# Reading an expert's gate and up weights with eight consecutive rows to a partition

## The chip, the cores and the metric

The kernel runs on one core of a Trainium2 chip. The metric is the device time of one execution in microseconds (us). Changes of under about 0.2% can't be told from no change here.

## The reference, cut to what matters

One inference step of a two-layer decoder trunk, for 256 prompt tokens and 64 sample tokens (320 in all), in float32. Each layer is a mixer (retention and block-sparse attention in layer 0, a state space scan in layer 1) and a mixture of experts. The experts are what the change touches; `t` holds the normed tokens, 320 x 1024:

```
h = silu(einsum('nd,edf->nef', t, w_g)) * einsum('nd,edf->nef', t, w_u)
h = h * gate[..., None]
out = einsum('nef,efd->nd', h, w_d)
```

There are 16 experts, w_g and w_u are (16, 1024, 512), w_d is (16, 512, 1024) for each layer, and `gate` is zero but for two experts of each token. The sum over d runs over 1024 rows of w_g and w_u. In which order these rows are taken doesn't matter, as long as the token's elements are taken in the same order.

## The kernel before, in words

The kernel writes each engine's program by hand, with semaphores between them. The parts of a layer follow one another; in each layer the mixture of experts is `moe_pe`, `moe_act`, `moe_dve`, `moe_pool` on the engines and `expert_piece` and `experts_sp` on the queue of SyncE (SP).

Routing. TensorE makes the router's logits (L1181), and turns the normed tokens, which lie as 8 blocks of 128 features by 320 tokens (`xnT`), into rows of tokens: 24 transposes in six groups, through two banks in turn (L1189). ScalarE copies each group into `xn_tok` (L1212). VectorE works out the route in a long chain of small steps (`route_dve`); in its middle TensorE counts with two kinds of matmul (L1195). Then GpSimd scatters the rows of `xn_tok` into slots in memory, sorted by expert (`x_slots`, L1659), and if no ordinary expert has over 64 tokens and no wide one over 96, the engines take the branch `few_*`, else the branch `experts_*`. In the profiled execution both layers take `few_*`.

The loop over experts (`few_pe`). An expert has two or three strips of 32 token slots: three for the first four positions, two for the other twelve. For each expert ScalarE loads its token rows from memory (L1523), TensorE transposes them (L1452) into `x_in`, features on the partitions. `gate_up` (L1466) multiplies a strip with the gate and up weights: 8 blocks k of 128 features, 4 matmuls each. Then come the transposed hidden values (L1475), `down` (L1486), and stores of the result rows (L1546). In one turn e of the loop TensorE does the first strip of `gate_up(e)`, the transposes, all of `down(e-1)` and the other strips of `gate_up(e)`.

The weights come through a ring of six slots of 2 MB: gate, up and down for an even and for an odd expert. SP issues them in order. For expert `at` it waits until `gate_up` of expert `at-2` is done, issues gate and up, waits until `down` of `at-2` is done, and issues down (`experts_sp`). So the loads run up to two experts ahead. The weights of the first two experts of a layer are issued before the loop; those of the other 14 in it. A slot is filled by `load_slot` (L227): row k*128 + p of a matrix goes to partition p as its k-th run. A gate or up matrix has rows of 512 float32, so each partition gets eight runs of 2 KB; a down matrix has rows of 1024, so four runs of 4 KB.

Of the kernel before, what the change touches and what calls it, by code (L numbers as in the profile page):

```python
# [19 lines left out]
P = 128  # L20
D_MODEL, SEQ, DEC_BATCH, DEC_SEQ, PAST_LEN, PAGE = 1024, 256, 8, 8, 2048, 128
KC = D_MODEL // P
# [10 lines left out]
N_EXPERTS, EXPERT_FF, MOE_GROUPS = 16, 512, 4  # L33
# [97 lines left out]
def build(nc, d):  # L131

    with ExitStack() as ctx:
        def sb(name, shape, dt=F32):
            return ctx.enter_context(nc.sbuf_tensor(name, shape, dt))
# [3 lines left out]
        def sem(name):  # L139
            if name not in sems:  # L140
                sems[name] = ctx.enter_context(nc.semaphore(name))
            return sems[name]


        ring = sb("ring", [P, N_SLOTS, SLOT])
        hT = sb("hT", [P, KC, NT])
        xnT = sb("xnT", [P, KC, NTP])
        catT = sb("catT", [P, 12, NT])
        arena = sb("arena", [P, 17100])
        ident = sb("ident", [P, P])  # L150
# [22 lines left out]
        def part(off, *shape, of=arena):  # L173

            n = int(np.prod(shape))
            v = of[:, off:off + n]
            names = "abcd"[:len(shape)]
            return v.rearrange(f"p ({' '.join(names)}) -> p {' '.join(names)}", **dict(zip(names[1:], shape[1:])))
# [44 lines left out]
        def load_slot(sp, s, src, cols=None):  # L223

            k = src.shape[0] // P
            dst = ring[:, s, 0:k * src.shape[1]].rearrange("p (k n) -> p k n", k=k)
            sp.dma_start(dst, src.rearrange("(k p) n -> p k n", p=P)).then_inc(sem(f"slot{s}_loaded"), 16)  # L227
# [16 lines left out]
        PIECES = [(slice(4 * h, 4 * h + 4), slice(P * t, P * t + n), n) for t, n in TILES for h in range(2)]  # L244
# [569 lines left out]
        def wait_pos(eng, s, value):  # L814

            if not (isinstance(value, int) and value <= 0):
                eng.wait_ge(sem(s), value)
# [339 lines left out]
        xn_tok = part(0, 3, D_MODEL)  # L1157
# [6 lines left out]
        MOVES = 6  # L1164
        HT = N_EXPERTS + 6

        def moved_in(i):
            return bank[3 + i % 2]
# [6 lines left out]
        def route_pe(pe, l):  # L1175
            pe.wait_ge(sem("wr_loaded"), 64)
            for t in range(3):
                for k in range(KC):
                    if t == 0:
                        pe.wait_ge(sem("xn_ready"), XN_BEFORE[1 + 2 * l] + k + 1)  # L1180
                    mm = pe.matmul(bank[0][:, 20 * t:20 * t + 20], xnT[:, k, P * t:P * t + P], wr[:, l, k, :],  # L1181
                                   start=(k == 0), stop=(k == KC - 1))
            mm.then_inc(sem("routed"), 1)

            for i, (t, half) in enumerate((t, half) for t in range(3) for half in range(2)):
                n = P if t < 2 else NS
                to_bank(pe, l, i)
                for c in range(4):
                    mm = pe.transpose(moved_in(i)[0:n, P * c:P * c + P], xnT[:, 4 * half + c, P * t:P * t + n], ident[:, :])  # L1189
                mm.then_inc(sem("moved"), 1)  # L1190

            pe.wait_ge(sem("route_step"), 6 * l + 3)
            for t in range(4):
                for u in range(min(t + 1, 3)):
                    mm = pe.matmul(bank[1][:, 16 * t:16 * t + 16], earlier[:, :] if u == t else ones[:, :], chosen[:, u, :],  # L1195
                                   start=(u == 0), stop=(u == min(t, 2)))
            mm.then_inc(sem("routed"), 1)

        def gate_rows_pe(pe, l):
            pe.wait_ge(sem("gates_sorted"), 8 * l + 8)  # L1200
            for t, n in ((0, P), (1, P), (2, NS)):
                mm = pe.transpose(bank[0][0:16, P * t:P * t + n], gate_at[0:n, t, :], ident[0:n, 0:n])
            mm.then_inc(sem("gate_turned"), 1)

        def route_act(act, own, l):
            for i in range(2):
                act.wait_ge(sem("route_step"), 6 * l + i + 1)
                own.step_to(act.activation(ra, ra, ACT.Exp), sem("route_exp"), 2 * l + i + 1)
            for i in range(6):
                t, n = i // 2, (P if i < 4 else NS)  # L1210
                act.wait_ge(sem("moved"), MOVES * l + i + 1)
                own.step_to(act.copy(xn_tok[0:n, t, 512 * (i % 2):512 * (i % 2) + 512], moved_in(i)[0:n, :]),  # L1212
                            sem("moved_taken"), MOVES * l + i + 1)
            own.settle()

        def gate_rows_act(act, l):
            act.wait_ge(sem("gate_turned"), l + 1)
            act.copy(gate_T[0:16, :], bank[0][0:16, 0:NT]).then_inc(sem("gates_moved"), 1)
            act.wait_ge(sem("gates_moved"), 33 * l + 1)

            act.dma_start(gate_dram[l], gate_T[0:16, :]).then_inc(sem("gates_moved"), 16)
            act.wait_ge(sem("gates_moved"), 33 * l + 17)
            act.dma_start(gates, gate_dram[l].rearrange("e n -> (e n)").rearrange("(a m) -> a m", a=1)
                          .to_broadcast([P, N_EXPERTS * NT]).rearrange("p (e n) -> p e n", e=N_EXPERTS))\
                .then_inc(sem("gates_moved"), 16)
# [96 lines left out]
        def over_experts(eng, own, turn, steps):  # L1322

            turn(0, 0, 0, first=True)
            turn(1, 1, 0)
            with eng.Fori(1, N_EXPERTS // 2) as i:
                if own:
                    own.turn(i, 1, steps)
                turn(2 * i, 0, i)
                turn(2 * i + 1, 1, i)  # L1330
                if own:
                    own.end(N_EXPERTS // 2 - 1)
            turn(N_EXPERTS, 0, N_EXPERTS // 2, last=True)
# [43 lines left out]
        def experts_act(act, l):  # L1377
            def turn(e, par, half, first=False, last=False):
                if not last:
                    for f in range(FC):  # L1380
                        act.wait_ge(sem("gu_ready"), 4 * e + f + 1 + UP * l)
                        wait_pos(act, "hid_done", 4 * e + f - 1 + UP * l)
                        act.activation(sil[:, f % 2, :], bank[1 + f % 2][:, 0:NT], ACT.Silu).then_inc(sem("sil_done"), 1)

            over_experts(act, None, turn, 0)
# [285 lines left out]
        def moe_pe(pe, l):  # L1671
            route_pe(pe, l)
            pe.wait_ge(sem("route_step"), 6 * l + 4)
            n = pe.value_load(route_i[0:1, 0:1], min_val=0, max_val=NT)
            with pe.If(n <= FITS):
                few_pe(pe, l)
            with pe.Else():
                gate_rows_pe(pe, l)
                experts_pe(pe, l)
                pe.sem_inc(sem("xs_turned"), 2 * N_EXPERTS)  # L1680
                pe.sem_inc(sem("hid_turned"), HT)

        def moe_act(act, own, l):
            route_act(act, own, l)
            act.wait_ge(sem("route_step"), 6 * l + 4)
            n = act.value_load(route_i[0:1, 0:1], min_val=0, max_val=NT)
            with act.If(n <= FITS):
                few_act(act, l)
            with act.Else():
                act.wait_ge(sem("rows_moved"), 144 * l + 96)  # L1690
                for par in range(2):
                    act.sem_inc(sem(f"x{par}_rows"), 128)
                    act.sem_inc(sem(f"y{par}_stored"), 512)
                act.sem_inc(sem("x_in_a"), N_EXPERTS)
                act.sem_inc(sem("y_taken_a"), ALL_STRIPS // 2)
                gate_rows_act(act, l)
                experts_act(act, l)

        def moe_dve(dve, own, l):
# [16 lines left out]
        def expert_piece(sp, l, e, par, q):  # L1716

            w = d[["w_expert_gate", "w_expert_up", "w_expert_down"][q]][l][bass.ds(e, 1)].rearrange("a k n -> (a k) n")
            load_slot(sp, 3 * par + q, w)

        def experts_sp(sp, l):

# [706 lines left out]
        @block.tensor  # L2429
        def _(pe):  # L2430
            turn_xn_pe(pe)
            even_proj_pe(pe)
            attention_pe(pe)
            even_out_pe(pe)
            moe_pe(pe, 0)
            for i in range(len(PIECES)):
                norm_part_pe(pe, 2, i)
            odd_setup_pe(pe)
            odd_turn_pe(pe)
            odd_groups_pe(pe)  # L2440
            odd_out_pe(pe)
            moe_pe(pe, 1)
            finish_pe(pe)
# [85 lines left out]
```

## Time and profile before

| | us |
|---|---|
| median of 3 runs | 1773.47 (1773.34 to 1773.96) |
| the profiled execution | 1776.61 |
| its span from the first to the last instruction | 1774.9 |
| TensorE busy with matmuls | 1463.7 (82%) |
| VectorE, ScalarE busy | 602.2, 386.7 |

The 401.87 MB of the whole execution move at 226 GB/s in the mean. The two expert loops lie at about 624 to 910 us and 1460 to 1746 us of the span. A share of the DMA engines over 1 means that packets overlap a little.

### The profile page before, as it was taken

The page shows a single profiled execution, that of the slowest core. Times are in us where ns is not written, and L with a number is a line of the kernel's source. Part 1 is how long each engine was busy: PE and PEld are TensorE (multiplying, and loading weights), DVE is VectorE, ACT ScalarE, POOL GpSimd, SP SyncE. Part 2 cuts the span into 40 slices and gives each one's busy share as a digit, 9 for nine tenths or more (in the row PEclk, how much of TensorE's full clock was granted, in tenths as well). Part 3 has the DMA queues.
Part 4 walks back from the last instruction along what each step waited for, and adds up shares of the span by engine and source line. Part 5 has one row for each costly group of instructions (what it writes and reads, how often), then busy time and mean ns, then how long its engine had stood idle before and what let it go on. Part 6 is the DMA issues. An engine that isn't in the chain of part 4 may idle for free. (4 is left out here: it accounts for less than half of the span.)

```text
span 1774.9 us, 31364 instructions
## 1 busy us (share of the span) xinstructions
PE 1463.7 (82%) x12787; PEld 968.0 (55%) x12787; DVE 602.2 (34%) x1490; ACT 386.7 (22%) x965; POOL 111.5 (6%) x187
## 2 busy tenths in 40 slices
PE   6999878888879498777844999999989949887875
PEld 3435655555557466454533766666646646554543
DVE  2250264544530411010113477777761131110102
ACT  1012254544530110000002333333321011000001
POOL 0002012222220100000020000000000010000001
PEclk9999898988989689898976999999989959988887
DMA  9275256867591569999981445444422197999993
GB/s 328 95 284 170 59 168 229 262 224 237 172 357 41 202 234 378 387 378 385 378 279 36 126 124 149 137 137 137 160 86 73 35 333 261 388 379 387 383 374 102
DMA packets 229106, 401.87 MB, mean 226 GB/s; under 512 B 14520, under 2 KB 100265, under 8 KB 228905
## 3 DMA queue, kind: packets, MB, share of 16 engines
q1 hardware_dynamic: 195520, 329.54, 53.0%
q0 software_dynamic: 14880, 48.98, 8.2%
q10 hardware_dynamic: 18556, 21.26, 4.1%
q8 instruction: 105, 1.72, 0.4%
q14 instruction: 45, 0.37, 0.1%
HBM read 362.81 MB, written 36.92 MB: 225 GB/s over the span
## 5 line engine op out<-in xcount | busy, mean ns | idle before, releaser
L1466 PE MATMUL bank<-ring,arena 128*32 128x256 f32 x4608 | 304.5, 424 | 99.3 <-issue 97.6
L1466 PEld LDWEIGHTS bank<-ring,arena 128*32 128x32 f32 x4608 | 191.6, 122 | 204.8 <-issue 147.2
L1990 PE MATMUL bank<-xnT,ring 128*128 128x320 f32 x768 | 217.5, 438 | 0.6 <-ACT catT L1932 0.6
L1990 PEld LDWEIGHTS bank<-xnT,ring 128*128 128x128 f32 x768 | 143.7, 191 | 63.2 <-issue 8.8
L1589 DVE TENSOR_TENSOR arena<-arena,bank 128x128 f32<-128x128 f32 x72 | 20.8, 288 | 387.4 <-ACT arena L1533 387.4
L1486 PE MATMUL bank<-ring,arena 128*32 128x256 f32 x2304 | 131.0, 380 | 5.1 <-issue 2.6
L835 PE MATMUL bank<-ident,ring 128*128 128x128 f32 x512 | 87.0, 316 | 30.1 <-DVE ring L1011 13.4
L1533 ACT ACTIVATE arena<-bank 128x128 f32<-128x128 f32 x72 | 20.0, 278 | 415.7 <-PE bank L1466 415.7
L1486 PEld LDWEIGHTS bank<-ring,arena 128*32 128x32 f32 x2304 | 86.4, 110 | 39.2 <-issue 9.1
L345 PE MATMUL bank<-ring,xnT 128*128 128x512 f32 x224 | 98.0, 595 | 0.0
L835 PEld LDWEIGHTS bank<-ident,ring 128*128 128x128 f32 x512 | 63.5, 158 | 50.3 <-DVE ring L1011 18.4
L777 POOL DMA_DIRECT2D ring<-in_cache_v x128 | 68.8, 538 | 273.6 <-PE bank L875 173.7
L1011 DVE COPY ring<-bank 128x512 f32<-128x512 f32 x64 | 44.1, 689 | 97.5 <-PE bank L835 97.5
L345 PEld LDWEIGHTS bank<-ring,xnT 128*128 128x128 f32 x224 | 42.0, 190 | 52.9 <-issue 52.7
L2367 PE MATMUL bank<-ring 128*128 128x320 f32 x256 | 69.6, 432 | 0.0
L933 ACT COPY ring<-bank 128x512 f32<-128x512 f32 x64 | 37.5, 586 | 115.4 <-PE bank L835 115.4
L2367 PEld LDWEIGHTS bank<-ring 128*128 128x128 f32 x256 | 48.6, 190 | 20.1
L1452 PE MATMUL bank<-ident,arena 64*128 64x64 f32 (+1 forms) x256 | 25.1, 241 | 35.7 <-DMA arena<-x_slots 35.7
L1600 DVE COPY arena<-bank 128x256 f32<-128x256 f32 x36 | 15.3, 425 | 115.4 <-PE bank L1486 115.4
L1126 PE MATMUL bank<-catT,ring 128*128 128x320 f32 x192 | 52.9, 433 | 0.5 <-DVE catT L1072 0.5
L1659 POOL DMA_INDIRECT x_slots<-arena,slot_i x12 | 11.4, 952 | 592.8 <-DVE slot_i L1313 589.8
L2265 DVE SCALAR_TENSOR_TENSOR arena<-arena,cos 128x256 f32<-128x256 f32 x96 | 46.5, 485 | 3.4
(371 smaller groups left out, 1865.6 us busy)
## 6 DMA issues: line engine op xcount, KB each, us to landing
ring<-in_w_expert_down SPq DMA_DIRECT2D x32, 2048.0 KB, 13.0
ring<-in_w_expert_gate SPq DMA_DIRECT2D x32, 2048.0 KB, 14.7
ring<-in_w_expert_up SPq DMA_DIRECT2D x32, 2048.0 KB, 20.7
ring<-in_cache_k SPq DMA_DIRECT2D x128, 256.0 KB, 3.4
ring<-in_cache_v POOLq DMA_DIRECT2D x128, 256.0 KB, 4.5
ring<-in_w_in_even SPq DMA_DIRECT2D x9, 2048.0 KB, 19.1
ring<-in_w_in_odd SPq DMA_DIRECT2D x16, 1024.0 KB, 11.7
ring<-in_w_in_odd SPq DMA_DIRECT2D x16, 512.0 KB, 11.3
```

Of the source, the lines that this page charges most:

```text
L345: mm = pe.matmul(b[:, :], xnT[:, k, P * t:P * t + P], slot_k[n % N_SLOTS][:, k, :], start=(k == 0), stop=(k == KC - 1))
L777: eng.dma_start(dst[:, k, :], d[cache][0][bass.ds(page, 1)].rearrange("a s h e -> s (a h e)"))\
L835: mm = pe.transpose(bank[j % 2][:, P * k:P * k + P], k_quarter[q][:, k, P * j:P * j + P], ident[:, :])
L933: act.copy(kT[:, q % 2, j, :], bank[0][:, :]).then_inc(sem("bank0_taken"), 1)
L1011: dve.tensor_copy(kT[:, q % 2, j, :], bank[1][:, :]).then_inc(sem("bank1_taken"), 1)
L1126: mm = pe.matmul(bank[c % 4][:, 0:NT], slot_f[W_OUT_SLOTS[k // 4]][:, k % 4, P * c:P * c + P], catT[:, k, :], start=(k == 0), stop=(k == 11))
L1452: mm = pe.transpose(bank[half][:, CAP * c:CAP * c + rows], x_rows[0:rows, par, P * (4 * half + c):P * (4 * half + c) + P], ident[0:rows, 0 ...
L1466: mm = pe.matmul(bank[2 + s][pair_rows(p), 0:256].rearrange("p (q n) -> p q n", q=2), x_in[par][:, k, 32 * s:32 * s + 32], w[:, :, k, P * ...
L1486: mm = pe.matmul(bank[6 + n % 2][pair_rows(c), 0:256], hid_t[:, s, 32 * f:32 * f + 32], slot_f[3 * par + 2][:, f, 256 * c:256 * c + 256], ...
L1990: mm = pe.matmul(bank[c % 3][:, 0:NT], w[:, k, P * (c % 4):P * (c % 4) + P], xnT[:, k, 0:NT], start=(k == 0), stop=(k == KC - 1))
L2265: own(dve.scalar_tensor_tensor(out=acc_p, in0=r[:, k:k + SEQ], scalar=w, in1=acc_p, op0=ALU.mult, op1=ALU.add))
L2367: mm = pe.matmul(bank[c % 4][:, 0:NT], slot_f[s][:, k, P * c:P * c + P], y_cat[:, 4 * s + k, :], start=(s == 0 and k == 0), stop=(s == 1 a ...
```

## The change

Gate and up matrices are loaded with rows 8p to 8p+7 on partition p, which is one run of 16 KB in memory; down is loaded as before. Block k of a slot then holds the features 8p + k instead of 128k + p. So that the tokens match, ScalarE's copy into `xn_tok` writes feature 8x + k to place 128k + x of the row; the transposes behind it then give `x_in` in the new order without further change. The branch `experts_*` uses `xnT` itself as the moving operand, so there TensorE and ScalarE first turn `xn_tok` back into `xnT` in the new order (`x_back_pe`, `x_back_act`), and the semaphore counts are set to fit.

```diff
+        def x_back_pe(pe, l):
+            for i, (c, cols, n) in enumerate(PIECES):
+                t = i // 2
+                wait_pos(pe, "x_in_a", N_EXPERTS * l + i - 1)
+                for j in range(4):
+                    mm = pe.transpose(moved_in(i)[:, P * j:P * j + n], xn_tok[0:n, t, P * (c.start + j):P * (c.start + j) + P], ident[0:n, 0:n])
+                mm.then_inc(sem("xs_turned"), 1)
+            pe.wait_ge(sem("x_in_a"), N_EXPERTS * l + len(PIECES))
+
+        def x_back_act(act, l):
+            for i, (c, cols, n) in enumerate(PIECES):
+                act.wait_ge(sem("xs_turned"), 2 * N_EXPERTS * l + i + 1)
+                act.copy(xnT[:, c, cols], moved_in(i)[:, :].rearrange("p (c n) -> p c n", c=4)[:, :, 0:n]).then_inc(sem("x_in_a"), 1)
...
                 act.wait_ge(sem("moved"), MOVES * l + i + 1)
-                own.step_to(act.copy(xn_tok[0:n, t, 512 * (i % 2):512 * (i % 2) + 512], moved_in(i)[0:n, :]),
+                by_row = xn_tok[0:n, t, :].rearrange("n (k x) -> n x k", k=KC)
+                own.step_to(act.copy(by_row[:, 64 * (i % 2):64 * (i % 2) + 64, :], moved_in(i)[0:n, :].rearrange("n (x k) -> n x k", k=KC)),
                             sem("moved_taken"), MOVES * l + i + 1)
...
             with pe.Else():
+                pe.wait_ge(sem("moved_taken"), MOVES * (l + 1))
+                x_back_pe(pe, l)
                 gate_rows_pe(pe, l)
                 experts_pe(pe, l)
-                pe.sem_inc(sem("xs_turned"), 2 * N_EXPERTS)
+                pe.sem_inc(sem("xs_turned"), 2 * N_EXPERTS - len(PIECES))
...
-                act.sem_inc(sem("x_in_a"), N_EXPERTS)
+                x_back_act(act, l)
                 act.sem_inc(sem("y_taken_a"), ALL_STRIPS // 2)
                 gate_rows_act(act, l)
+                act.sem_inc(sem("x_in_a"), N_EXPERTS - len(PIECES))
...
             w = d[["w_expert_gate", "w_expert_up", "w_expert_down"][q]][l][bass.ds(e, 1)].rearrange("a k n -> (a k) n")
-            load_slot(sp, 3 * par + q, w)
+            if q == 2:
+                load_slot(sp, 3 * par + q, w)
+            else:
+                sp.dma_start(ring[:, 3 * par + q, :], w.rearrange("(p k) n -> p (k n)", p=P)).then_inc(sem(f"slot{3 * par + q}_loaded"), 16)
```

## Rows read from the trace of the kernel before

**Rows 1.** The page: busy tenths, DMA share and GB/s in 40 slices.

```profile
PE   6999878888879498777844999999989949887875
DMA  9275256867591569999981445444422197999993
GB/s 328 95 284 170 59 168 229 262 224 237 172 357 41 202 234 378 387 378 385 378 279 36 126 124 149 137 137 137 160 86 73 35 333 261 388 379 387 383 374 102
```

**Rows 2.** Busy times by stretch inside the two loops; the first row names the columns.

```profile
core 0: us, PE busy (x) PEld busy (x) DVE busy (x) ACT busy (x) POOL busy (x), PEclk, DMA share, GB/s
660.00:680.00 20.00, 18.18 (x321) 12.65 (x313) 2.74 (x7) 1.73 (x6) 0.00 (x0) 1.00 1.05 386
740.00:760.00 20.00, 16.29 (x262) 11.04 (x258) 2.18 (x6) 1.67 (x5) 0.00 (x0) 0.91 1.05 384
1570.00:1590.00 20.00, 16.77 (x242) 10.84 (x238) 1.76 (x5) 1.30 (x4) 0.00 (x0) 0.85 1.04 383
```

**Rows 3.** TensorE's longest wait: us in total, times, longest.

```profile
PE bank L1466 <- issue: 97.6, 28, 5.9
```

**Rows 4.** Timeline of layer 0's loop, chosen rows: start, us, engine, work, idle before.

```profile
657.33 3.66 PE L1466 MATMUL bank<-ring,arena 128*32 128x256 f32 x64 [0.37 <-issue]
...
694.12 0.53 SPq L227 DMA_DIRECT2D ring<-in_w_expert_up  x1
...
704.62 0.37 SPq L227 DMA_DIRECT2D ring<-in_w_expert_down  x1
...
708.25 0.38 SPq L227 DMA_DIRECT2D ring<-in_w_expert_gate  x1
...
712.57 5.35 PE L1466 MATMUL bank<-ring,arena 128*32 128x256 f32 x64 [4.58 <-issue]
...
872.08 0.38 SPq L227 DMA_DIRECT2D ring<-in_w_expert_gate  x1
```

**Rows 5.** DMA issues of the expert weights: count, KB each, median us to landing.

```profile
ring<-in_w_expert_down SPq DMA_DIRECT2D x32, 2048.0 KB, 13.0
ring<-in_w_expert_gate SPq DMA_DIRECT2D x32, 2048.0 KB, 14.7
ring<-in_w_expert_up SPq DMA_DIRECT2D x32, 2048.0 KB, 20.7
```

**Rows 6.** Full queue: DMA view of 910.5-912, 1008-1010, 1433-1438 and 533-536 us.

```profile
DMA packets 871, 0.44 MB, mean 297 GB/s; under 512 B 9, under 2 KB 870, under 8 KB 871
...
DMA packets 682, 0.70 MB, mean 349 GB/s; under 512 B 1, under 2 KB 682, under 8 KB 682
...
DMA packets 960, 1.93 MB, mean 387 GB/s; under 512 B 16, under 2 KB 16, under 8 KB 960
...
DMA packets 305, 1.24 MB, mean 414 GB/s; under 512 B 1, under 2 KB 1, under 8 KB 305
```

**Rows 7.** DMA view of 1342-1347, 1456.8-1461, 700-880 us; queue: packets, MB, share.

```profile
DMA packets 42, 0.44 MB, mean 88 GB/s; under 512 B 15, under 2 KB 15, under 8 KB 15
q10 hardware_dynamic: 42, 0.44, 37.2%
...
DMA packets 216, 0.79 MB, mean 187 GB/s; under 512 B 24, under 2 KB 24, under 8 KB 216
q10 hardware_dynamic: 216, 0.79, 64.9%
...
q8 instruction: 17, 0.28, 0.6%
```

**Rows 8.** ScalarE's copies by form, and the routing of layer 1 in the timeline.

```profile
L1212 ACT COPY arena<-bank 128x512 f32<-128x512 f32 x8 | 4.5, 582 | 2.0 <-PE bank L1189 2.0
L2123 ACT COPY arena<-bank 128x64 f32<-128x64 f32 x32 | 7.1, 222 | 0.0
L2141 ACT COPY arena<-bank 128x128 f32<-128x128 f32 x16 | 4.3, 266 | 9.5 <-DVE arena L2226 9.5
...
1438.81 0.61 PE L1195 MATMUL bank<-arena,earlier 128*128 128x16 f32 x2 [0.49 <-DVE arena L1280]
```

## The prediction

> **What bounds the kernel now.** I read the page's 40 slices first. There are two blocks in which the DMA share stays at 9 tenths and the rate near 380 GB/s, about a third of the span [rows 1]. They are the two loops over experts. The table by stretch says it more sharply: the DMA share is 1.04 to 1.05 and the rate 383 to 386 GB/s, in both layers, while TensorE, the busiest engine, has free time in each 20 us [rows 2]. Then the list of waits: TensorE's longest wait by far stands before the first strip of `gate_up`, 97.6 us in 28 times, put down to "issue", that is to nothing that the profile shows [rows 3]. 28 is the number of experts whose weights are loaded in the loops, 14 in each layer, and the instruction waits there for the slots of gate and up. So it waits for the weights.
>
> The timeline shows the order in one turn [rows 4]. The up matrix issued at 694.12 is needed at 712.57, where TensorE has stood 4.58 us. When the next gate matrix is issued, at 708.25, the queue still holds the rest of that up matrix (4.3 us) and a whole down matrix issued at 704.62 (32 packets of 4 KB on each engine, 5.05 us by the price below): over 9 us of work. The queue never runs dry, which is why the median landing takes 13.0 to 20.7 us [rows 5]. From 708.25 to 872.08, nine gate issues apart, an expert takes 163.83 / 9 = 18.2 us. That is the pace of the DMA engines, and any time that they save there comes off the end.
>
> **What a packet costs.** A run in memory becomes a packet; the rate by its size is read from stretches with a full queue and one size [rows 6]. 16 engines times the stretch, divided by the data packets (those under 512 B are completions, one more is of another queue):
> - 512 B: 24 us / 861 = 27.9 ns
> - 1 KB: 32 us / 681 = 47.0 ns
> - 2 KB, expert weights themselves: 80 us / 944 = 84.7 ns
> - 4 KB, a down matrix: 48 us / 304 = 157.9 ns
>
> The first and the last give a line of 37.14 ns for each KB and 9.3 ns for each packet. It puts 1 KB at 46.5 and 2 KB at 83.6 ns, so all four sizes lie on it.
>
> **The change part by part.**
>
> *The loads.* A gate and an up matrix are now 2048 packets of 2 KB, 128 on each engine: 128 x 84.7 ns = 10.84 us. After it they are 256 packets of 16 KB, 16 on each engine. No row shows 16 KB in a full queue, so I bound it. If 16 KB goes at the rate of the nearest size, 4 KB, the pair costs 64 x 157.9 ns = 10.11 us and 0.73 us is saved. By the line a packet takes 9.3 + 16 x 37.14 = 604 ns, the pair 9.66 us, and 1.18 us is saved. With no cost for a packet at all, 16 x 594 ns = 9.51 us, 1.33 us saved. From the other side there are rows of lone 16 KB packets that are slower; they are the rival below. Over 28 pairs the three are 20.6, 33 and 37 us. I take nine tenths of the line's value, 30 us: four sizes lie on it, but it is drawn to four times its last point.
>
> On this cost there is a rule that would make it smaller. The Trainium skill, in "DMA: Bandwidth & Descriptors", section "Why small descriptors are slow (HBM only)", gives a fixed overhead of about three cycles for each packet, and its section on where 436 GB/s comes from has the fabric at 850 MHz. By an estimate from that page a packet's fixed part is 3.5 ns, the saving 112 x 3.5 ns = 0.4 us a pair, and the sum 11 us. The rows have 9.3 ns in place of 3.5.
>
> *Does all of it reach the end?* The mean wait is 97.6 / 28 = 3.5 us, three times the saving, so TensorE can follow. Only the first waits of a loop are shorter: 0.37 us at 657.33 [rows 4]. What TensorE can't take there isn't lost. The engines go on with what is queued, and the later waits, such as the 4.58 us, shrink by all that was saved so far. So 14 pairs count in each layer. The other two pairs of a layer are loaded before its loop, behind other work, and count nothing: the scatter of the token rows and not the weights comes last there.
>
> *SP's queue.* The number of DMA instructions and of waits is the same, and each has an eighth of the runs. SP waits for TensorE between them, so nothing is gained or lost. Behind the loads stand ScalarE's token rows and result stores, on another queue of the same engines. They may have to let 16 KB pass where it was 2 KB, so they may land later; I put it at 16 packets of a store times 0.5 us, 8 us. They are needed two experts later, some 36 us at the pace above. It costs nothing; without that cover it would be up to 8 us an expert.
>
> *ScalarE's copies.* Six a layer, 582 ns each [rows 8], now write with 512 bytes between neighbours. No row shows such a write. The nearest is a copy in runs of 8 elements, 128x64 in 222 ns, where the contiguous 128x128 (266) and 128x512 (582) give 266 - 64 x 0.82 = 213 ns. So I take nothing, with double the time as the other end. What comes after: the transposes of the last groups wait for the first copies, and TensorE's count after them stands 0.49 us waiting for VectorE [rows 8]. That is the cover. Three copies lie in a row before the last transposes, so at double time they'd be late by 3 x 0.58 - 0.49 = 1.25 us a layer, 2.5 us in all, and the whole route and the scatter would follow.
>
> *The rest.* TensorE's matmuls and weight loads read the same addresses and shapes, so `gate_up` costs the same. The turning back stands in the branch that isn't taken: the costly matmuls are those of L1466, in both layers [rows 4, 3]. The longer program costs nothing I can see a row for; no instruction of it runs.
>
> *Sum.* 30 us off the profiled execution's 1776.61 gives 1746.6. That execution was 3.1 us over the median of the runs, so the time is 1773.47 - 30 = 1743.5 us.
>
> **The rivals.**
>
> *A. The line bends: 16 KB goes no faster than 4 KB.* For it: nothing measured beyond 4 KB, and from 512 B to 4 KB each doubling gives less (297, 349, 387, 414 GB/s). Against: that is what a line with a fixed part does. It saves 20.6 us or less: 1753 us, up to 1763 where half of that is kept.
>
> *B. Nothing comes off.* Something other than the engines' packets sets the pace, the memory for example, or a piece is only there when its slowest engine is done. Against: 2 KB and 4 KB packets of the same weights differ by 7% in a full queue. 1773 us, or with slow copies 1776.
>
> *C. Slower: long packets don't overlap.* The kernel has 27 packets of 16 KB in the convolution tails' stores. They took 37.2% of 16 x 5 us, 1.10 us each [rows 7]. In the loop itself 17 packets of instructions, 16 KB each, took 0.6% of 16 x 180 us, 1.02 us each [rows 7]. That is over the 678 ns of eight packets of 2 KB. For a lone packet it needn't mean much: the token rows' 192 packets of 4 KB took 64.9% of 16 x 4.2 us, 227 ns [rows 7], 1.44 times their price in a full queue. By that factor 16 KB would cost 1.10 / 1.44 = 0.766 us, the pair 12.26 us, and 28 pairs 40 us more: 1813 us. The point that decides is 678 ns; each 10 ns above it costs 16 x 28 x 10 ns = 4.5 us. Were it the full 1.10 us, 28 x 6.8 = 190 us would be added. Against it stands the line: nothing in it shows the overlap lessening with size.
>
> **How the numbers follow.** The forecast has a chance of 0.54, A 0.25, B 0.08, C 0.13. The forecast and A lie between 1737 (no cost per packet, 37 us) and 1763; outside are B and C, 0.21 together, less the weak ends. So the range is 1737 to 1763. A measurement of this kernel can tell some 0.2%, 3.5 us, from no change. Faster by more than that are the forecast and nearly all of A, 0.79; within it 0.08; slower 0.13.
>
> **What would show it.** In the loops: about an eighth as many packets for gate and up, a rate above 400 GB/s between the stores, an expert in about 17.1 us instead of 18.2, and a wait before `gate_up` of some 65 us in place of 97.6. A copy at L1212 of over 0.75 us would show the cover used up. I'd be wrong if a 16 KB packet in the loop takes over 678 ns, if the DMA share falls under 1 in the loops (then issue or TensorE sets the pace), or if the token rows come late (a wait at L1452 inside the loop).

## The result and the profile after

The changed kernel takes 1764.45 us (median of 17 runs, 1750.59 to 1774.73), the kernel before beside it 1776.39 us (17 runs). The ratio is 0.9928, interval [0.9906, 0.9950]: 12.7 us faster (8.9 to 16.7). The direction was right; 30 us were forecast, and the time lies just above the range. The kernel before was 3 us slower here than the 1773.47 us that the range was drawn from; as a gain the range was 10.5 to 36.5 us, and 12.7 us lies near its weak end.

The page after, in 40 slices, and its queue of weights. The same two blocks of full DMA share stand there [rows 1], at some 395 GB/s instead of 380; the queue of the weights had 195,520 packets before and has 138,176 now.

```profile
DMA  9275157768672469999981435544432086999993
GB/s 330 96 286 171 60 152 231 226 219 258 214 297 104 166 212 395 388 399 383 408 280 44 128 109 150 149 142 138 129 120 73 0 346 250 385 400 383 401 391 106
...
q1 hardware_dynamic: 138176, 329.54, 51.5%
```

The table by stretch after, columns as in [rows 2], with one stretch more, the start of the loop:

```profile
640.00:660.00 20.00, 19.86 (x362) 13.66 (x355) 2.56 (x7) 2.06 (x6) 0.00 (x0) 1.00 0.79 284
660.00:680.00 20.00, 19.71 (x355) 13.64 (x349) 3.03 (x8) 1.97 (x6) 0.00 (x0) 1.00 1.02 392
740.00:760.00 20.00, 16.84 (x302) 11.61 (x294) 2.18 (x6) 1.68 (x5) 0.00 (x0) 1.00 1.02 375
1570.00:1590.00 20.00, 17.06 (x294) 11.49 (x286) 2.26 (x7) 1.84 (x6) 0.00 (x0) 1.00 1.01 368
```

The first sign that the forecast fails: the rate should have been above 400 GB/s, and in the stretches of [rows 2] it went from 386 to 392, from 384 to 375 and from 383 to 368. In the first 20 us TensorE is busy throughout, and the engines' share is 0.79. TensorE's longest wait, in the list of waits, has come down by 11 us from [rows 3] to 86.9 us, and stands 25 times instead of 28; a total of some 65 us was forecast:

```profile
PE bank L1481 <- issue: 86.9, 25, 6.2
```

The timeline, as [rows 4]. From 708.62 to 866.16 are nine experts, (866.16 - 708.62) / 9 = 17.50 us each where it was 18.2 and 17.1 was forecast. The wait before the same expert's first strip is 4.75 us where it was 4.58: not smaller at all.

```profile
708.62 0.34 SPq L1740 DMA_DIRECT2D ring<-in_w_expert_gate  x1
...
713.11 5.05 PE L1481 MATMUL bank<-ring,arena 128*32 128x256 f32 x64 [4.75 <-issue]
...
866.16 0.34 SPq L1740 DMA_DIRECT2D ring<-in_w_expert_gate  x1
```

ScalarE's copies by form, as [rows 8]. They take 1.78 times as long as before, near the doubled time that the forecast named as the other end:

```profile
L1227 ACT COPY arena<-bank 128x512 f32<-128x512 f32 x8 | 7.6, 1036 | 0.6 <-PE bank L1189 0.6
L1227 ACT COPY arena<-bank 64x512 f32<-64x512 f32 x4 | 3.8, 1040 | 0.5 <-PE bank L1189 0.5
```

And the place of their cover, in layer 1's routing. The first count of L1195, which stood 0.49 us waiting before [rows 8], starts here with no wait listed:

```profile
1435.48 0.45 PE L1195 MATMUL bank<-arena,earlier 128*128 128x16 f32 x2
```

From the first transposes of the tokens to the scatter of their rows it took 1429.56 to 1446.56, 17.00 us, and takes 1426.02 to 1443.08, 17.06 us. The cover was used up, but it held.

Where the time came from is read from the loop's first gate issue to TensorE's start behind the last up matrix. Layer 0 before:

```profile
640.17 0.39 SPq L227 DMA_DIRECT2D ring<-in_w_expert_gate  x1
...
890.67 5.05 PE L1466 MATMUL bank<-ring,arena 128*32 128x256 f32 x64 [5.56 <-issue]
```

And after:

```profile
643.27 0.35 SPq L1740 DMA_DIRECT2D ring<-in_w_expert_gate  x1
...
885.91 5.35 PE L1481 MATMUL bank<-ring,arena 128*32 128x256 f32 x64 [3.06 <-issue]
```

It took 250.5 and 250.1 us in the two layers, and takes 242.6 and 241.9. That is 8 us for 14 pairs, 0.57 us a pair where 1.18 was reckoned. So the question is where half of the gain of a pair went. The two loops give 16 us, and the two profiled executions differ by 12: the rest of the program was 4 us longer in the changed kernel's. Such a difference outside the loops says little, since the first gate issue of layer 0's loop comes anywhere from 634 to 646 us in the traces of the eight kernels here that leave no work out (the two, e2, e3 and e12 to e15).

### The profile page after: what moved, and what is told of

It reads as the page before. It is cut to its first block and busy times, and to the rows that moved or that the text cites. A ratio compares the mean times of both kernels' runs of the same rounds, so it can differ in the third digit from the quotient of the medians.

```text
span 1762.8 us, 31364 instructions
## 1 busy us (share of the span) xinstructions
PE 1463.2 (83%) x12787; PEld 967.0 (55%) x12787; DVE 602.1 (34%) x1490; ACT 391.4 (22%) x965; POOL 111.6 (6%) x187
## 3 DMA queue, kind: packets, MB, share of 16 engines
q1 hardware_dynamic: 138176, 329.54, 51.5%
## 5 line engine op out<-in xcount | busy, mean ns | idle before, releaser
L1481 PE MATMUL bank<-ring,arena 128*32 128x256 f32 x4608 | 299.9, 419 | 88.7 <-issue 86.9
L1501 PE MATMUL bank<-ring,arena 128*32 128x256 f32 x2304 | 131.0, 380 | 5.1 <-issue 2.6
L835 PE MATMUL bank<-ident,ring 128*128 128x128 f32 x512 | 91.2, 327 | 27.8 <-DVE arena L1053 11.1
```

What stands on the lines that cost most here:

```text
L835: mm = pe.transpose(bank[j % 2][:, P * k:P * k + P], k_quarter[q][:, k, P * j:P * j + P], ident[:, :])
L1481: mm = pe.matmul(bank[2 + s][pair_rows(p), 0:256].rearrange("p (q n) -> p q n", q=2), x_in[par][:, k, 32 * s:32 * s + 32], w[:, :, k, P * ...
L1501: mm = pe.matmul(bank[6 + n % 2][pair_rows(c), 0:256], hid_t[:, s, 32 * f:32 * f + 32], slot_f[3 * par + 2][:, f, 256 * c:256 * c + 256], ...
```

## The experiments

Four sets. The first asks for the price of a packet, the second whether TensorE or the stores are in the way, the third takes the rest of the loop's traffic away piece by piece, the fourth tests the cause that was left. Letters stand for theories within a set; P is a packet's price in e1 to e3 and the partitions in e12 to e15.

**e1_probe: the price by itself.** Behind the end of the kernel before, the same engines load gate matrices with nothing beside them, in runs of 2, 4, 8 and 16 KB, and then once more with sets of result stores.

```diff
+ for m, (r, stores) in enumerate(((1, 0), (2, 0), (4, 0), (8, 0), (1, 1), (2, 1), (4, 1), (8, 1))):
+     for n in range(18):
...
+         sp.dma_start(ring[:, s, :].rearrange("p (h m) -> p h m", h=8 // r), w.rearrange("(h p r) n -> p h (r n)", p=P, r=r))
```

> The kernel before, with a measurement behind its end: 18 loads of 2 MB of gate weights in a queue that is kept full, in runs of 2, 4, 8 and 16 KB, first alone and then with a result store of 4 x 64 KB in 1 KB runs beside every third load. Theory P (the price: a 16 KB packet costs more than the line says): 18 loads alone take about 97.5, 91, 90 and 90 us (387, 414, 420, 420 GB/s, a 16 KB packet about 626 ns), and a set of stores costs the same beside every size. Theory Q (the price is as forecast, and small packets of other queues lose more beside long ones): 97.5, 91, 88 and 87 us alone (16 KB at 604 ns, 434 GB/s), and a set of stores costs at least 0.5 us more beside 16 KB than beside 2 KB.

The table by stretch of the four phases without stores (2, 4, 8 and 16 KB), columns as in [rows 2]:

```profile
1785.00:1862.00 77.00, 0.00 (x0) 0.00 (x0) 0.00 (x0) 0.00 (x0) 0.00 (x0) 0.50 1.05 387
1870.00:1960.00 90.00, 0.00 (x0) 0.00 (x0) 0.00 (x0) 0.00 (x0) 0.00 (x0) 0.50 1.03 410
1968.00:2050.00 82.00, 0.00 (x0) 0.00 (x0) 0.00 (x0) 0.00 (x0) 0.00 (x0) 0.50 1.01 422
2060.00:2142.00 82.00, 0.00 (x0) 0.00 (x0) 0.00 (x0) 0.00 (x0) 0.00 (x0) 0.50 1.01 429
```

16 engines at 429 GB/s move 16 KB (16,384 bytes) each in 611 ns; the line had 604. A pair costs 16 x 611 ns = 9.78 us and saves 10.84 - 9.78 = 1.06 us. With the six sets of stores the loads of a phase took 2.5, 2.7 and 2.9 us longer from the first packet to the last in runs of 4, 8 and 16 KB, about half a us a set; while a set passes beside the loads, the rate by the trace's packets is 395 GB/s beside 2 KB and 428 beside 16 KB. So neither theory holds: the price was nearly right, and the stores by themselves don't cost more beside long packets.

**e2_runs8k and e3_runs4k: shorter runs in the kernel.** Four or two rows in a run, with the tokens written to match.

```diff
- sp.dma_start(ring[:, 3 * par + q, :], w.rearrange("(p k) n -> p (k n)", p=P))
+ sp.dma_start(ring[:, 3 * par + q, :].rearrange("p (h m) -> p h m", h=2), w.rearrange("(h p r) n -> p h (r n)", p=P, r=4))
```

> Gate and up in runs of 8 KB (four consecutive rows to a partition, twice), the tokens' rows written to match. Theory P: a packet of 8 KB costs no more by the byte than one of 16 KB, so the loops shrink as much as with 16 KB, 16 us, and the time is 10 to 16 us under the kernel before. Theory Q: half as long packets lose half as much beside the stores, so the loops shrink by more than with 16 KB, 20 us or more, and the time is 18 us or more under the kernel before.

> Gate and up in runs of 4 KB (two consecutive rows to a partition, four times), the tokens' rows written to match. A pair costs 10.11 us by the rows of before, 0.73 less than in runs of 2 KB. Theory P: part of it is lost as with 16 KB, the loops shrink by 10 to 14 us. Theory Q: next to nothing is lost beside the stores, the loops shrink by 20 us and the kernel is as fast as or faster than with 16 KB.

8 KB runs: 1759.07 us, ratio 0.9872 [0.9834, 0.9909]. 4 KB runs: 1763.55 us, 0.9911 [0.9881, 0.9942]. Both intervals overlap that of the changed kernel. 4 KB runs win as much as 16 KB ones, though by e1 their pair saves 10.84 x (1 - 387 / 410) = 0.61 us and that of 16 KB 1.06. In the loop something eats the more, the longer the packets are. On their own theories the two runs don't decide: in the two loops e2 takes off 17.7 us and e3 14.0, near P's numbers (16, and 10 to 14) and under Q's 20, while e2's whole time, 22.8 us less by the ratio, would fit Q.

**e4 to e7: TensorE, and the stores.** e4 (2 KB) and e5 (16 KB) leave out three quarters of the product of `gate_up`, e6 (2 KB) and e7 (16 KB) the stores of the results. So these kernels, and e8 to e11 below, don't compute the layer's result; each ran once, and only the pace of the loop is read.

```diff
-                 for k in range(KC):
+                 for k in (0, KC - 1):          # e4, e5
...
-                 for c in range(4):
-                     act.dma_start(y_dram[...], y_rows[...]).then_inc(sem(f"y{e % 2}_stored"), 16)
+                 act.sem_inc(sem(f"y{e % 2}_stored"), 64)      # e6, e7
```

> The kernel before with TensorE's share of the loop made small: `gate_up` multiplies two of the eight blocks of rows (k = 0 and 7), 16 matmuls to a strip instead of 64; every load, store and wait stays. It leaves out three quarters of that product, so only the time of layer 0's loop is read. A strip falls from 3.66 to about 0.9 us, a turn with three strips from 17.0 to about 9 us, so the DMA engines set the pace in every turn. Theory D (in the loop as it is TensorE hands the slots out late, so with faster packets the DMA engines stand idle): from the first gate issue to TensorE's start behind the last up matrix it takes about 14 x 17.9 = 250 us, the same as before, since this queue was full anyhow. Theory S (the loop's other traffic, the result stores above all, takes more from the loads than by itself): the same 250 us. It is the base for the next run.

> The changed kernel with the same cut in `gate_up`. Theory D: with TensorE out of the way the 16 KB runs bring what their packets cost by themselves, 1.07 us for each pair, so the stretch from the first gate issue to the start behind the last up matrix is 14 x 1.07 = 15 us shorter than in e4_light_2k (about 235 us). Theory S: it is shorter by no more than in the whole kernels, 8 us (0.57 us a pair).

> The kernel before without the stores of the results in the loop (the semaphore is counted up in their place); the experts' results are missing in the output, so layer 0's loop alone is read. A set of stores is 512 packets of 512 B, 0.9 to 1.0 us of all engines. Both theories: turns with two strips go from 18.2 to about 17.2 us.

> The changed kernel without the stores of the results. Theory S: without them the two-strip turns show the whole saving of the packets, 1.07 us under e6_nostore_2k, about 16.1 us. Theory D: TensorE's turn stays as long as it was (three strips 17.0 us, the hand-over of the slots as late), so the turns are 0.7 us or less under e6_nostore_2k, about 16.5 us or more, and the first turns stay at 17.0 us.

The timeline gives the pace by TensorE's starts behind the first and the last up matrix, 13 turns apart. e4:

```profile
650.74 1.93 PE L1466 MATMUL bank<-ring,arena 128*32 128x256 f32 x16 [7.95 <-issue]
...
881.54 1.94 PE L1466 MATMUL bank<-ring,arena 128*32 128x256 f32 x16 [7.00 <-issue]
```

e5:

```profile
648.39 1.93 PE L1481 MATMUL bank<-ring,arena 128*32 128x256 f32 x16 [7.10 <-issue]
...
873.52 1.94 PE L1481 MATMUL bank<-ring,arena 128*32 128x256 f32 x16 [4.98 <-issue]
```

230.80 / 13 = 17.75 us against 225.13 / 13 = 17.32 us. TensorE waits 5 to 10 us in every turn, and still a pair saves 0.43 us only. Theory D falls: it isn't TensorE that hands out slots too late.

Without the stores, nine turns of two strips apart, e6:

```profile
712.51 6.56 PE L1466 MATMUL bank<-ring,arena 128*32 128x256 f32 x64 [4.07 <-issue]
...
868.58 1.94 PE L1466 MATMUL bank<-ring,arena 128*32 128x256 f32 x16 [3.06 <-issue]
```

e7:

```profile
707.49 3.66 PE L1481 MATMUL bank<-ring,arena 128*32 128x256 f32 x64 [1.60 <-issue]
...
860.41 3.66 PE L1481 MATMUL bank<-ring,arena 128*32 128x256 f32 x64 [1.24 <-issue]
```

17.34 us a turn against 16.99: 0.35 us, where theory S wanted 1.07. It falls as well. (A store set is 256 packets of 1 KB, not the 512 of 512 B that the expectation of e6 says.)

**e8 to e11: the rest of the traffic.** From e4 and e5 the token rows are taken out from the third expert on (e8, e9), then the stores too (e10, e11).

```diff
-                 act.dma_start(x_rows[0:rows, par, :], x_dram[...]).then_inc(sem(f"x{par}_rows"), 16)
+                 if e < 2:
+                     act.dma_start(x_rows[0:rows, par, :], x_dram[...]).then_inc(sem(f"x{par}_rows"), 16)
+                 else:
+                     act.sem_inc(sem(f"x{par}_rows"), 16)
```

> e4_light_2k with the token rows of the third and later experts not loaded (the semaphore is counted up instead, so the rows of the first two experts are multiplied again; three quarters of `gate_up` are still left out). Read is the mean turn, by the waits before the first strip. With the rows a turn takes 17.8 us; the 64 packets of 4 KB are 0.63 us of all engines by their price. All theories: about 17.1 us.

> e5_light_16k without the same token rows. There a turn takes 17.4 us with them, only 0.4 us under the 2 KB runs, where the packets alone have 1.07. Theory R (the token rows cost more beside packets of 16 KB): 16.0 to 16.2 us, so the difference to e8_norows_2k grows to about 1 us. Theory W (the result stores do) and theory M (the weights themselves do, by the change between pieces of 16 KB and of 4 KB): 16.7 us, the difference stays at 0.4 us.

> e8_norows_2k without the result stores as well: in the loop the DMA engines move weights alone (and instructions). By the prices of full queues a turn is 10.84 + 5.11 = 15.95 us.

> e9_norows_16k without the result stores as well. Theories R and W: the whole saving is there, 14.9 us, 1.07 us under e10_bare_2k. Theory M: no more than 0.5 us under e10_bare_2k, about 15.5 us.

The same two rows of the timeline, e8:

```profile
650.10 1.93 PE L1466 MATMUL bank<-ring,arena 128*32 128x256 f32 x16 [6.53 <-issue]
...
866.57 1.94 PE L1466 MATMUL bank<-ring,arena 128*32 128x256 f32 x16 [6.48 <-issue]
```

e9:

```profile
641.03 1.93 PE L1481 MATMUL bank<-ring,arena 128*32 128x256 f32 x16 [5.35 <-issue]
...
845.05 1.94 PE L1481 MATMUL bank<-ring,arena 128*32 128x256 f32 x16 [5.65 <-issue]
```

e10:

```profile
648.16 1.94 PE L1466 MATMUL bank<-ring,arena 128*32 128x256 f32 x16 [6.03 <-issue]
...
856.77 1.94 PE L1466 MATMUL bank<-ring,arena 128*32 128x256 f32 x16 [6.70 <-issue]
```

e11:

```profile
637.70 1.94 PE L1481 MATMUL bank<-ring,arena 128*32 128x256 f32 x16 [5.06 <-issue]
...
833.59 1.77 PE L1481 MATMUL bank<-ring,arena 128*32 128x256 f32 x16 [4.52 <-issue]
```

A thirteenth of each difference, in us a turn:

| in the loop | 2 KB runs | 16 KB runs | saved by 16 KB |
|---|---|---|---|
| weights, stores, token rows (e4, e5) | 17.75 | 17.32 | 0.43 |
| weights, stores (e8, e9) | 16.65 | 15.69 | 0.96 |
| weights (e10, e11) | 16.05 | 15.07 | 0.98 |
| so the token rows cost | 1.10 | 1.63 | -0.53 |
| so the stores cost | 0.60 | 0.62 | -0.02 |

Layer 1's loop in the same six traces repeats it: 0.33, 0.92 and 1.02 us saved in the three lines, so the rows take back 0.59. Theory R stands: the weights save 0.96 to 0.98 us, and the token rows take back 0.53. Theories W and M fall. e8 and e9 were below their numbers (17.1, and 16.0 to 16.2), since the rows cost more than the 0.63 us of their full-queue price, at either length.

Now the rows can be looked at in the whole kernels. The DMA issues from 710 to 850 us give the loads' median time to landing, first before and then after:

```profile
arena<-x_slots ACTq DMA_DIRECT2D x8, 256.0 KB, 7.3
...
arena<-x_slots ACTq DMA_DIRECT2D x8, 256.0 KB, 9.8
```

The table by stretch, columns as above, in stretches in which the packets of one load of token rows pass. The kernel before:

```profile
722.90:725.20 2.30, 2.30 (x48) 1.72 (x44) 0.31 (x1) 0.00 (x0) 0.00 (x0) 1.00 1.02 281
759.40:761.70 2.30, 2.30 (x52) 1.66 (x47) 0.41 (x1) 0.00 (x0) 0.00 (x0) 1.00 1.03 280
```

The changed kernel; the last row is a stretch without token rows:

```profile
722.90:727.80 4.90, 3.47 (x67) 2.21 (x56) 0.71 (x2) 0.28 (x1) 0.00 (x0) 1.00 0.99 323
811.50:816.20 4.70, 3.49 (x67) 2.21 (x56) 0.71 (x2) 0.28 (x1) 0.00 (x0) 1.00 1.00 297
...
733.50:741.50 8.00, 7.91 (x114) 4.95 (x109) 1.05 (x3) 1.02 (x3) 0.00 (x0) 0.81 1.03 433
```

The engines' share is 1 in all of them, so a look at the share shows nothing; but while token rows pass, weights and rows together go at some 300 GB/s, and with 16 KB packets the rows take twice as long to pass. Worked out from the packets of the traces, from the first packet's start to the last one's end, all complete loads from 700 to 850 us:

```
token rows:                  mean time of a load    rate meanwhile
before, 2 KB runs            2.16 us                288 GB/s
e3, 4 KB runs                2.76 us                298 GB/s
e2, 8 KB runs                3.29 us                297 GB/s
changed kernel, 16 KB runs   4.80 us                318 GB/s
```

That explains e2 and e3: the longer the run, the more the weights save and the longer the slow stretch lasts. An estimate from this table and e1's rates: a load of rows loses its time x (1 - rate / e1's rate), 0.55, 0.75, 0.97 and 1.24 us, so beside 4, 8 and 16 KB it takes back 0.20, 0.42 and 0.69 us more than beside 2 KB. In the two loops (28 turns) these kernels gain 0.50, 0.63 and 0.57 us a turn, which falls short of the pair's 0.61, 0.90 and 1.06 by 0.11, 0.27 and 0.49: less than the estimate, but growing with the run as it does.

**e12 to e15: why the rows are slow.** They go to 64 partitions, a row of 4 KB to each. e12 (16 KB runs of the weights), e13 (2 KB) and e14 (8 KB) write half a row to each of 128 partitions; e15 halves the packets too, but stays with 64 partitions.

```diff
+                 if STRIPS[e] == 2:               # e12 to e14
+                     act.dma_start(x_rows[:, par, 0:512], src.rearrange("r (h n) -> (r h) n", h=2)).then_inc(sem(f"x{par}_rows"), 16)
...
+                     for j in range(2):
+                         mm = pe.transpose(bank[half][:, P * j:P * j + P], x_rows[:, par, P * (2 * half + j):P * (2 * half + j) + P], ident[:, :])
...
+                     act.copy(x_in[e % 2][:, :, 0:rows].rearrange("p (h j) r -> p h j r", h=2)[:, :, 0:2, :],
+                              bank[0][:, 0:2 * P].rearrange("p (j r h) -> p h j r", j=2, h=2)).then_inc(sem("x_in_a"), 1)
...
+                 for h in range(2):               # e15
+                     act.dma_start(x_rows[0:rows, par, 512 * h:512 * h + 512], x_dram[32 * BEFORE[e]:32 * BEFORE[e + 1], 512 * h:512 * h + 512])
```

> The changed kernel, and the token rows of experts with two strips go to all 128 partitions: half a row (2 KB) to a partition, 128 packets, where 64 partitions got a row of 4 KB each. TensorE turns them with four transposes of 128x128 instead of eight of 64x64, and the two copies out of PSUM sort row and half. The result is that of the reference. By e5 and e9 the 64 packets cost 1.63 us of a turn beside 16 KB runs, by e4 and e8 1.10 us beside 2 KB. Theory P (rows in half of the partitions are held up at those partitions' side, and the weights with them): the rows cost their full-queue price, 128 x 84.7 / 16 = 0.68 us, so some 0.95 us comes off each of 22 turns, 20 us under the changed kernel (about 0.980 of the kernel before). Theory X (it is the alternation between two queues that costs, packet by packet, wherever the rows go): eight row packets on each engine instead of four between 16 KB packets, so the time is that of the changed kernel (0.993) or longer.

> The kernel before with the same wide token rows. Theory P: 1.10 - 0.68 = 0.42 us off each of 22 turns, 9 us (0.995), so that 16 KB runs gain about 22 to 25 us on top of it instead of 12.7. Theory X: the same as before (1.00) or slower.

> The 8 KB runs of e2 with the wide token rows. Theory P: e2's 0.987 less about 0.9 us on 22 turns, 0.977 to 0.981; it says which length of run is best once the rows are out of the way. Theory X: 0.987 or more.

> A control for e12: the changed kernel with each load of token rows as two of half a row (2 KB), 128 packets as in e12, but to the same 64 partitions; nothing else moves. Theory P: no gain, 0.993 of the kernel before, and a turn as long as in the changed kernel. If the smaller packets alone made e12 faster, this one gains as much.

| kernel | median us | ratio to before (1780.94 us here) |
|---|---|---|
| e12, 16 KB, 128 partitions | 1734.48 | 0.9751 [0.9721, 0.9780] |
| e13, 2 KB, 128 partitions | 1759.29 | 0.9896 [0.9864, 0.9928] |
| e14, 8 KB, 128 partitions | 1737.85 | 0.9763 [0.9731, 0.9795] |
| e15, 16 KB, 64 partitions, half rows | 1766.00 | 0.9910 [0.9875, 0.9944] |

The table by stretch while token rows pass, e12:

```profile
726.80:732.60 5.80, 3.83 (x72) 2.47 (x64) 0.72 (x2) 0.28 (x1) 0.00 (x0) 1.00 1.00 407
777.60:782.80 5.20, 3.71 (x71) 2.37 (x60) 0.72 (x2) 0.28 (x1) 0.00 (x0) 1.00 0.93 332
809.00:814.40 5.40, 3.91 (x75) 2.53 (x64) 0.71 (x2) 0.28 (x1) 0.00 (x0) 1.00 1.00 410
```

The same of e13, with 2 KB runs:

```profile
713.40:716.30 2.90, 2.90 (x60) 2.10 (x55) 0.43 (x1) 0.00 (x0) 0.00 (x0) 1.00 1.05 386
747.00:749.80 2.80, 2.80 (x60) 2.05 (x55) 0.43 (x1) 0.00 (x0) 0.00 (x0) 1.00 1.05 389
```

The same of e15:

```profile
725.50:732.60 7.10, 3.56 (x68) 2.27 (x60) 0.72 (x2) 0.28 (x1) 0.00 (x0) 0.99 0.99 330
744.70:750.70 6.00, 3.47 (x67) 2.21 (x56) 0.71 (x2) 0.28 (x1) 0.00 (x0) 1.00 0.98 290
```

With as many packets of the same size on the same queue, the rate is 407 to 410 GB/s when they go to all partitions and 290 to 330 when they go to half. (In e12's passage at 777.6 us the engines were not full, with a share of 0.93, so its 332 GB/s is a queue that ran short and not a slow row.) Taking turns with another queue costs little: e12's rows take even longer to pass (5.73 us in the mean), and little is lost in that time. Theory X falls, and the smaller packets alone gain nothing (e15). e12 differs from e15 in more than the partitions (one transfer for two, four transposes for eight), but the rate during the passage is a matter of the transfers alone, and TensorE had time to spare: it still waits 69.0 us in e12 (the line below). In memory, e15 reads half rows 4 KB apart where e12 reads the rows through; but the changed kernel reads them through too, and is about as slow as e15 (297 and 323 GB/s above).

With the rows out of the way 16 KB runs bring 0.9896 - 0.9751 = 1.45% (some 0.4 either way), 25.8 us: what the forecast had promised, less a seventh. e12 beats both kernels, the one before by 44 us and the changed one by some 31 (0.9928 - 0.9751, both against the kernel before). Its page and its list of waits:

```profile
GB/s 319 116 292 153 67 135 249 257 252 260 192 315 94 147 207 412 418 425 411 407 284 21 128 121 147 143 147 143 117 117 94 1 317 217 416 418 419 420 402 106
```

```profile
PE bank L1485 <- issue: 69.0, 22, 5.8
```

Two things more. e14 is level with e12, so with wide rows 8 KB runs do as well as 16 KB ones. And both gains are over theory P's numbers: 9 us was expected of e13 and 18.5 came; of e12 20 us under the changed kernel was expected and some 31 came, though with intervals of 6 us either way. In the traces the two loops alone give 17.5 and 25.4 us. Over the same thirteen turns of layer 0 as in e4 to e11 the whole kernels take 17.95 (before), 17.39 (changed), 17.30 (e13) and 16.43 us (e12). If a turn without rows takes e8's 16.65 or e9's 15.69 there too, narrow rows cost 1.30 and 1.70 us, and wide ones 0.65 and 0.74, about the 0.68 of their full-queue price. So theory P would be right on the wide rows, and the narrow ones would cost more in the whole kernels than in e4 and e5; why, no run here shows.

The rate above 400 GB/s and the wait of some 65 us that the forecast gave as its signs stand here, in the kernel with wide token rows, and not in the changed kernel.

## Why the prediction was off

- **Bound.** Right: the DMA engines' time in the two loops over experts is what the end hangs on. With three quarters of `gate_up` left out a turn still takes 17.75 us (e4), where the kernel before has 17.95 over the same thirteen turns.
- **Price of a packet.** Nearly right: 611 ns against 604 in e1, a pair 1.06 us against 1.18, and 0.96 to 0.98 in the loop without token rows (e8 to e11). That is 28 x 0.97 = 27 us of the 33. The Trainium skill's three cycles a packet ("DMA: Bandwidth & Descriptors", "Why small descriptors are slow (HBM only)") would be 3.5 ns, by the prediction's estimate; eight packets of 2 KB at 84.7 ns against one of 611 ns give 67 / 7 = 9.5 ns. That the time came out near the 11 us of that rule is chance.
- **SP's queue: the step that failed.** The prediction said of the token rows and stores behind the loads that they may land later and "It costs nothing". The token rows do land later (median 7.3 us before and 9.8 after, 710 to 850 us), and nobody waits for them in the loop, as forecast. But the price was never in the landing. While 64 partitions' rows pass, the engines move some 300 GB/s instead of 380 to 430, and 16 KB packets stretch that time from 2.2 to 4.8 us. In the kernels with the light `gate_up` this takes back 0.53 us a turn, which would be 15 us over 28 turns; 27 - 15 = 12 us is close to the 12.7 us of the medians. In the loops of the whole kernels it is less: 16 KB runs take off 16.0 us there with narrow rows (before to changed) and 24.0 us with wide ones (e13 to e12), so the rows take back 8 us. The size of this step in the whole kernel thus stays open between 8 and 15 us. The sum had left every part of the turn but the pair as it was.
- **A row was misread.** The token rows' 192 packets at 187 GB/s [rows 7] were taken for a property of lone packets, a factor of 1.44 for rival C. Nothing of the weights was beside them, and the engines were busy for 64.9% of that stretch only; but at 227 ns a packet, 16 busy engines would move 16 x 4,096 bytes / 227 ns = 289 GB/s, against the 414 of 4 KB packets of weights [rows 6]: a sign that a load of token rows is slow by itself. (Those two loads have 96 rows each; what e12 and e15 show is for 64.) The Trainium skill has this in "SBUF — State Buffer", section "Door 1: The DMA port swizzle (why `[64,N]` ≈ `[32,N]`)": partitions 0 to 63 reach 8 of the 16 ports through which DMA gets into SBUF, and its measured rate there is 196 GB/s for 1 MiB. The traces agree with the consequence (290 to 330 GB/s against 407 to 410 for a mix with weights); the ports themselves no run here shows.
- **Catching up.** The claim that time which TensorE can't take at first isn't lost was nearly right. TensorE sets the first turns, 17.0 us with three strips and no wait. With wide rows the stretch of a layer falls from 241.4 to 230.1 and from 241.7 to 229.0 us (e13, e12): 24 of 27 us.
- **ScalarE's copies.** Taken at nothing, which is what came out, though not for the reason given: each takes 1.04 us instead of 0.58, and the cover was just enough. The sign named for a cover used up, a copy over 0.75 us, came true, and no time was lost by it: whether time is lost is read from the routing's stretch behind the copies (17.00 and 17.06 us).
- **Rivals.** A gives the time nearest to the result, but its mechanism isn't what happened: 16 KB packets go at 429 GB/s, 4 KB ones at 410. C's point was 678 ns, and the packet takes 611; the 1.1 us of lone packets meant nothing, as argued. B's "something other than the packets" was half of the truth, and was dismissed with a full queue in which no token rows ran.

## What to carry to other kernels

A full DMA share says that the engines are occupied, not that they move bytes: read the rate stretch by stretch, and find which transfer passes where it is low. When one transfer's packets are made longer, price again every other transfer that shares the engines, above all those that fill only part of the partitions: their slow time grows with the length of what they take turns with. Where the DMA engines set the pace, a transfer to 64 partitions can be worth spreading over 128 even at twice the packets: here that alone gained 18.5 us (e13) beside the 12.7 us of the change, with intervals that overlap, and both together 44 us.

## What the runs showed of the hardware that was not expected

- Packets of a second queue that go to half of the partitions slow the first queue's as well: 288 GB/s for both together, where 2 KB packets alone have 387 and the same rows over all partitions leave 386 to 389 (two passages in e13).
- The stores, in packets of 1 KB, each out of 32 partitions and the four of a set out of all, do no such thing: 0.60 us a turn beside 2 KB and 0.62 beside 16 KB, and in e1 the rate stays at 395 to 428 GB/s while a set passes. Whether that is for their direction or for the four together, no run here shows.
- A copy from PSUM that writes each element 512 bytes behind the last takes 1036 ns for 128x512, where the contiguous one takes 582; runs of two, four and eight rows (e3, e2, the changed kernel) make no difference (1.03 to 1.06 us).
